# Loads of x and of the first weights issued behind the jump, and two steps put ahead of decay products on even cores

## The chip, the cores and the metric

The kernel runs on the eight NeuronCores of one Trainium2 chip. Each core has five engines that run side by side and meet through semaphores: the TensorE (matrix products), the VectorE, the ScalarE, GpSimd and the Sync engine. Here GpSimd and Sync mostly issue transfers (DMAs), which are carried out by the 16 transfer engines of the core. The metric is the device time of the slowest core in microseconds (us). The two executed programs, one for even and one for odd cores, lie in one instruction stream per engine: each engine reads the number of its core and branches.

## What is computed

One hybrid decoder layer over x (4 sequences of 2048 tokens, width 2048): a norm, one input projection that feeds a retention head group and an SSD (Mamba-2) head group, one output projection with residual, a norm, a squared-ReLU MLP with residual and a last norm. The part that matters here is the SSD group:

```python
xbc = silu(causal_depthwise_conv(xbc, conv_w, conv_b))     # conv steps
xs, bm, cm = split(xbc)
dt = softplus(dt + dt_bias)
L = exp(where(causal, a_cs[l] - a_cs[s], -inf))            # decay between tokens of a chunk
cb = einsum('bnlgk,bnsgk->bnlsg', cc, bc)
y_diag = einsum('bnlsg,bnlsge,bnsgep->bnlgep', cb, L, xc)  # inside the chunk
...                                                        # states of the chunks and y_off
y_ssd = (y_diag + y_off + d_skip * xs) * silu(z)           # z: the gate product
y_ssd = y_ssd * rsqrt(mean(y_ssd ** 2) + EPS) * ssd_norm_w
```

## The kernel before

**Split.** Each pair of cores takes one sequence. The even core takes the first 1104 tokens (9 chunks of 128), the odd core the other 944, for which it first works out the state that the 1104 tokens leave (its prefix: NX = 9 more tiles of x). Scan and projections come first, the MLP after, which is the longer part.

**Order.** Nothing is scheduled at run time. `ORDER` lists, for even cores (0) and odd cores (1), the steps of the TensorE, ScalarE and VectorE one after the other. A step of the TensorE's list is `name.unit.chunk...@bank`: the number behind @ is the bank of PSUM (of 8) that it writes. An engine works through its own list in order; before a step it waits for the semaphores of what it needs. `Banks.take` adds one wait: the reader of what was last in that bank. The steps of this study:
- `norm.i`: the ScalarE squares tile i of x (L1538) and takes the root, the VectorE scales it (L1968). `T.i`: transposes on the TensorE (L1053).
- `v0.i`: the product of tile i with w_v0 (L1065).
- `conv.S.u.k`: one of six convolution products of unit u (16 matmuls, L1121). The ScalarE takes the first tap (L1574), the VectorE the others (L2029, L2032), and the VectorE's last one frees the bank.
- `L.u.c.q@b`: four matmuls (L1190) that lay out the decay of chunk c for four heads; the ScalarE takes eight heads' exponential in two steps of four activations (L1669).
- `tX.u.c`: five transposes (L1208, L1209), copied by the ScalarE (L1683). `z.u.c`: the gate product (16 matmuls, L1220), read by the ScalarE (L1693).
- `M.u.c`: the VectorE's product of decay and CB (L2153), which `Yd.u.c` (L1248 on) needs. `S`, `Yo`, `CB`: single matmuls of the state, the output from the state, and C times B.

The ScalarE's list, which the change leaves alone, has around this place:

```python
conv.S.1.4 dtM.3 silu.S.1.3 tX.0.0 z.0.0 silu.S.1.4 tX.0.1 L.0.0.0 L.0.0.1 L.0.1.0 S.0.0 L.0.1.1 L.0.2.0 tX.0.2
L.0.2.1 gate.0.0 S.0.1 conv.S.1.5 z.0.1 z.0.2
```

**Transfers.** Sync issues x0 and the small constants ahead of the jump, in `first_loads_sync`. GpSimd issues x1, x2 and the weight w_v0 in `first_loads_gpsimd`, also ahead of it. Behind the jump `gpsimd_program` goes on with weight(1) (w_xs on even cores, w_b on odd ones), x3, x4 and the rest, mostly without waits. `branch` reads the core's number (L496) and jumps (L497): the odd program lies right behind the jump, the even one far behind that.

Of the kernel before, what the change touches and what calls it, by code (L numbers as in the profile page):

```python
# [7 lines left out]
F32 = mybir.dt.float32  # L8
BF16 = mybir.dt.bfloat16
# [13 lines left out]
POS_CST, POS_SLOT = 0, 4992  # L23
POS_X = [166080, 174272, 190592]
# [19 lines left out]
            T.4.1@6 conv.S.0.2@7 conv.S.0.3@0 v0.4@1 T.5.0@3 T.5.1@4 T.6.0@5 T.6.1@6 v0.5@7 T.7.0@2 T.7.1@3 v0.6@1  # L44
            conv.S.0.4@4 conv.S.0.5@5 T.8.0@7 T.8.1@6 conv.S.1.0@0 v0.7@1 v0.8@2 conv.S.1.1@3 conv.S.1.2@7 CB.0.0@6 tX.0.0@4
            z.0.0@5 Yo.0.0@1 dtS.0@0 dtG.0@2 dtG.1@3 dtG.2@7 conv.S.1.3@2 CB.0.1@3 conv.S.1.4@7 L.0.0.0@0 L.0.0.1@6 L.0.1.0@3
            L.0.1.1@2 L.0.2.0@4 L.0.2.1@5 tX.0.1@7 conv.S.1.5@1 S.0.0@7 z.0.1@0 Yd.0.0@7 Yo.0.1@6 S.0.1@3 CB.0.2@2 tX.0.2@7
            z.0.2@3 Yd.0.1@4 Yo.0.2@2 conv.S.2.0@7 Yd.0.2@5 L.1.3.0@6 S.0.2@4 conv.S.2.1@0 L.1.3.1@3 L.1.4.0@1 L.1.4.1@2 L.1.5.0@4
            L.1.5.1@5 conv.S.2.2@6 CB.1.3@7 tX.1.3@3 z.1.3@7 Yo.1.3@1 conv.S.2.3@3 Yd.1.3@2 S.1.3@1 CB.1.4@4 conv.S.2.4@0 tX.1.4@5
            conv.S.2.5@2 z.1.4@1 Yo.1.4@4 Yd.1.4@5 S.1.4@6 CB.1.5@7 tX.1.5@3 z.1.5@1 Yo.1.5@0 conv.S.3.0@6 L.2.6.0@3 S.1.5@4  # L50
            conv.S.3.1@7 Yd.1.5@5 L.2.6.1@1 L.2.7.0@2 L.2.7.1@0 L.2.8.0@4 L.2.8.1@3 conv.S.3.2@6 CB.2.6@5 tX.2.6@1 z.2.6@2
# [442 lines left out]
def branch(engine, first, second):  # L494

    second_core = engine.partition_id() % 2  # L496
    with engine.If(second_core):  # L497
        second(engine)
    with engine.Else():
        first(engine)  # L500


def build_program():
    nc = bass.Bass("TRN2", target_bir_lowering=False, dynamic_dma_scratch_size=8192)

    def din(name, shape):
        return nc.dram_tensor(name, shape, F32, kind="ExternalInput").ap()

    io = {
        "x": din("x", [SEQ, D]),  # L510
        "xT": din("xT", [16, 128, SEQ]),
        "w_k": din("w_k", [4, 128, 4096]),
        "w_q": din("w_q", [4, 128, 4096]),
        "w_v": din("w_v", [3, 128, 4096]),
        "w_g0": din("w_g0", [128, 4096]),
        "w_vg": din("w_vg", [6, 128, 4096]),
        "w_v0": din("w_v0", [128, 16 * 272]),
        "w_xs": din("w_xs", [4, 128, 4096]),
        "w_b": din("w_b", [2, 128, 2048]),
        "w_bc": din("w_bc", [2, 128, 4096]),  # L520
        "w_z": din("w_z", [4, 128, 4096]),
        "w_out": din("w_out", [8, 128, 4096]),
        "w_up": din("w_up", [32, 128, 4096]),
        "w_down": din("w_down", [8, 128, 4, 4096]),
        "cst": din("cst", [128, C_END]),
        "cstb": din("cstb", [128, B_END]),
        "rope_p": din("rope_p", [128, 2, NCP * 128]),
        "rope_m": din("rope_m", [128, 2, SEQ]),
        "nfwb": din("nfwb", [128, 2048]),
        "y": nc.dram_tensor("y", [16, 128, FIRST], F32, kind="ExternalOutput").ap(),  # L530
        "y_turned": nc.dram_tensor("y_turned", [384, 2048], F32, kind="ExternalOutput").ap(),
    }
    es = contextlib.ExitStack()
    arena = es.enter_context(nc.sbuf_tensor("arena", [128, ARENA], U8))
    psum = es.enter_context(nc.psum_tensor("psum", [128, 4096], F32))
    sems = {}

    def sem(name):
        if name not in sems:
            sems[name] = es.enter_context(nc.semaphore(name))  # L540
        return sems[name]

    def place(p, n, dt):
        return arena[:, p:p + n * SIZE[dt]].bitcast(dt)

    def first_loads_sync(q):
        q.dma_start(out=place(POS_X[0], 2048, F32), in_=io["x"][0:128, :]).then_inc(sem("x_in0"), 16)
        q.dma_start(out=place(POS_CST, C_SMALL, F32), in_=io["cst"][:, 0:C_SMALL]).then_inc(sem("cst_in"), 16)

    def first_loads_gpsimd(g):  # L550
        for i in (1, 2):
            g.dma_start(out=place(POS_X[i], 2048, F32), in_=io["x"][i * 128:i * 128 + 128, :]).then_inc(sem(f"x_in{i}"), 16)
        g.dma_start(out=place(POS_SLOT, 16 * 272, BF16), in_=io["w_v0"]).then_inc(sem("slot_in0"), 16)

    parts = [core_program(io, arena, psum, sem, core) for core in range(2)]
    with nc.Block() as block:
        block.tensor(lambda e: branch(e, parts[0][0], parts[1][0]))
        block.scalar(lambda e: branch(e, parts[0][1], parts[1][1]))
        block.vector(lambda e: branch(e, parts[0][2], parts[1][2]))
        block.gpsimd(lambda e: (first_loads_gpsimd(e), branch(e, parts[0][3], parts[1][3])))  # L560
        block.sync(lambda e: (first_loads_sync(e), branch(e, parts[0][4], parts[1][4])))
    es.close()
    return nc


def core_program(io, arena, psum, sem, core):
# [1933 lines left out]
    def gpsimd_program(g):  # L2500
        w = Waits(g)

        def weight(n):
            name, src, shp = plan[n]
            landed = slots.claim(w, name)
            g.dma_start(out=at(slotpos[slots.at(name)[0]], shp, BF16).rearrange("p a b -> p (a b)"), in_=src).then_inc(landed, 16)

        def load_x(i):
            g.dma_start(out=xst[i][0:size(i)], in_=io["x"][i * 128:i * 128 + size(i), :]).then_inc(x_in[i], 16)
# [7 lines left out]
        def decay_heads():  # L2517
            g.dma_start(out=SEL.rearrange("p h n -> p (h n)"), in_=io["cstb"][:, B_SEL:B_END]).then_inc(sel_in, 16)

        slots.claim(w, "v0")  # L2520
        weight(1)
        load_x(3)
        load_x(4)
# [231 lines left out]
```

## Time and profile before

| | us |
|---|---|
| median of 3 runs | 1538.36 |
| lowest and highest of them | 1537.82, 1646.15 |
| the profiled execution | 1538.37 |
| span of its slowest core (5) | 1536.8 |
| spans of the eight cores | 1532.7 to 1536.8 |
| TensorE busy with matmuls, core 5 | 1498.9 (98%) |
| VectorE, ScalarE, GpSimd busy | 1071.2, 456.9, 102.2 |

The span runs from the first to the last instruction of a core; the time adds what lies around it. PE is the TensorE's matmuls, PEld its loads of weights, DVE the VectorE, ACT the ScalarE, POOL GpSimd, SP the Sync engine; a q behind a name is the engine's sequencer. PEclk is the clock granted to the TensorE, 1.00 for 2.4 GHz and 0.50 for 1.2 GHz. Idle time of an engine costs only where the chain to the end goes through it.

### The profile page before, as it was taken

Reading aid. Unit: us, or ns where it says so; the run is one execution under the profiler, and the core shown is the slowest. Engines: PE = TensorE matmul, PEld = TensorE weight load, DVE = VectorE, ACT = ScalarE, POOL = GpSimd, SP = SyncE. Lnnn points to the kernel's source line nnn. Section 1 sums busy time; section 2 is a strip of 40 time slices with the busy share of each in tenths; the row PEclk is TensorE's granted clock in tenths of the full one; section 3 lists DMA queues with packets and bytes.
Section 4 is the critical chain, followed back from the end, with each engine's and each line's share of the span. In section 5 each row is a group of like instructions: output and inputs, shape, how many; then the busy total and the mean of one; then the engine's idle time right before and its main releaser. Section 6 shows DMA issues by size and latency. Waiting matters only on the chain.

```text
span 1536.8 us, 28941 instructions; the slowest of 8 cores (1532.7 to 1536.8 us)
## 1 busy us (share of the span) xinstructions
PE 1498.9 (98%) x10338; PEld 961.6 (63%) x10338; DVE 1071.2 (70%) x2188; ACT 456.9 (30%) x967; POOL 102.2 (7%) x165
## 2 busy tenths in 40 slices
PE   4999999999999999999999999999999999999997
PEld 3788888766667566669984444444444444444476
DVE  4678665888887565564698876776677667787546
ACT  4542332688763222222332100210021002200243
POOL 2000000000000000000000000000000000000060
PEclk9999999999999999999999999999999999999999
DMA  9963441524154353277316466556655765566656
GB/s 234 240 157 79 109 83 29 99 33 105 25 90 83 68 93 56 56 145 225 57 29 110 72 95 108 93 88 90 109 89 83 96 112 93 82 95 101 106 106 186
DMA packets 44293, 154.08 MB, mean 100 GB/s; under 512 B 3216, under 2 KB 28080, under 8 KB 32112
## 3 DMA queue, kind: packets, MB, share of 16 engines
q0 software_dynamic: 34064, 124.98, 47.6%
q1 hardware_dynamic: 9936, 26.90, 5.3%
q8 instruction: 87, 1.43, 0.4%
q14 instruction: 62, 0.51, 0.1%
q10 hardware_dynamic: 144, 0.26, 0.0%
HBM read 260.39 MB, written 7.73 MB: 174 GB/s over the span
## 4 chain that ended last, share of the span: by engine, by line
PE 90%; DVE 3%; DMA 3%; issue 2%; ACT 0%; POOL 0%; POOLq 0%; DVEq 0%; ACTq 0%; SPq 0%
PE psum L1450 41%; PE psum L1121 9%; PE psum L1273 7%; PE psum L1075 6%; PE psum L1385 6%; PE psum L1308 5%; DMA arena<-x 3%; PE psum L1220 3%; PE psum L1478 2%; PE psum L1501 1%; PE psum L1065 1%; PE psum L1302 1%; PE psum L1406 1%; PE psum L1504 1%; DVE arena L2378 1%
## 5 line engine op out<-in xcount | busy, mean ns | idle before, releaser
L1450 PE MATMUL psum<-arena 128*128 128x472 bf16 x3304 | 659.3, 362 | 1.5 <-DVE arena L2378 1.4
L1450 PEld LDWEIGHTS psum<-arena 128*128 128x128 bf16 x3304 | 322.9, 98 | 337.2 <-issue 4.1
L2442 DVE TENSOR_TENSOR arena<-arena,psum 128x472 f32<-128x472 f32 x224 | 144.3, 645 | 76.5 <-PE psum L1450 71.1
L1121 PE MATMUL psum<-arena 128*128 128x372 bf16 (+3 forms) x1056 | 163.2, 308 | 0.1
L2378 DVE TENSOR_TENSOR arena<-arena,psum 128x472 f32<-128x472 f32 x155 | 99.8, 644 | 81.2 <-PE psum L1450 76.0
L1121 PEld LDWEIGHTS psum<-arena 128*128 128x128 bf16 x1056 | 100.9, 97 | 48.5 <-issue 0.5
L1850 ACT ACTIVATE arena<-psum 128x472 f32<-128x472 f32 x31 | 17.5, 564 | 356.0 <-PE psum L1450 353.3
L1075 PE MATMUL psum<-arena 128*128 128x256 bf16 (+1 forms) x1008 | 115.4, 273 | 0.0
L1273 PE MATMUL psum<-arena 128*128 128x256 bf16 (+2 forms) x768 | 109.0, 297 | 0.2 <-ACT arena L1683 0.2
L1075 PEld LDWEIGHTS psum<-arena 128*128 128x128 bf16 (+1 forms) x1008 | 99.1, 100 | 11.2
L1385 PE MATMUL psum<-arena 128*128 128x236 bf16 x1024 | 104.1, 264 | 0.0
L1385 PEld LDWEIGHTS psum<-arena 128*128 128x128 bf16 x1024 | 100.0, 98 | 3.6 <-issue 0.2
L2029 DVE SCALAR_TENSOR_TENSOR arena<-psum,arena 128x368 f32<-128x368 f32 (+3 forms) x132 | 74.9, 567 | 29.8 <-ACT arena L1574 22.8
L1273 PEld LDWEIGHTS psum<-arena 128*128 128x128 bf16 x768 | 74.0, 98 | 26.4 <-issue 0.4
L1308 PE MATMUL psum<-arena 128*128 128x512 bf16 (+1 forms) x384 | 86.4, 379 | 0.0
L1861 ACT ACTIVATE arena<-psum 128x472 f32<-128x472 f32 x31 | 17.5, 564 | 174.5 <-PE psum L1450 174.5
L1308 PEld LDWEIGHTS psum<-arena 128*128 128x128 bf16 (+1 forms) x384 | 37.3, 98 | 41.4 <-issue 0.4
L1574 ACT ACTIVATE arena<-psum,arena 128x368 f32<-128x368 f32 (+3 forms) x66 | 41.7, 634 | 62.2 <-PE psum L1121 61.9
L1220 PE MATMUL psum<-arena 128*128 128x512 bf16 (+1 forms) x256 | 57.7, 379 | 0.0
L2302 DVE TENSOR_TENSOR arena<-arena,psum 128x236 f32<-128x236 f32 x64 | 25.2, 397 | 35.2 <-PE psum L1385 35.1
L2387 DVE SCALAR_TENSOR_TENSOR arena<-arena 128x472 bf16<-128x472 f32 x67 | 43.6, 650 | 7.7 <-DVE arena L2378 0.9
L1804 ACT ACTIVATE arena<-arena 128x236 f32<-128x236 f32 x64 | 25.3, 399 | 76.9 <-DVE arena L2302 76.8
(227 smaller groups left out, 1789.2 us busy)
## 6 DMA issues: line engine op xcount, KB each, us to landing
arena<-w_up POOLq DMA_DIRECT2D x32, 1024.0 KB, 8.5
arena<-w_down POOLq DMA_DIRECT2D x32, 896.0 KB, 9.2
arena<-x SPq DMA_DIRECT2D x8, 1024.0 KB, 6.4
arena<-w_xs POOLq DMA_DIRECT2D x8, 1024.0 KB, 11.2
arena<-w_k POOLq DMA_DIRECT2D x8, 1024.0 KB, 12.7
arena<-w_out POOLq DMA_DIRECT2D x8, 1024.0 KB, 11.5
arena<-xT SPq DMA_DIRECT2D x16, 472.0 KB, 13.4
arena<-x POOLq DMA_DIRECT2D x7, 1024.0 KB, 19.6
```

What stands on the lines that cost most here:

```text
L1075: m = t.matmul(bank(b)[0:size(i), j * 256:(j + 1) * 256], lhsT=xnP[:, dc, xs(i)], rhs=W(wname)[:, dc, :], start=dc == 0, stop=dc == 15)
L1121: m = t.matmul(bank(b, n + 4), lhsT=W(wname)[:, dc, co:co + 128], rhs=xn[:, dc, t0:t0 + n + 4], start=dc == 0, stop=dc == 15)
L1220: m = t.matmul(bank(b)[0:own(c)], lhsT=xnM[:, dc, xs(NX + c)], rhs=W(f"z{g}{dc // 8}")[:, dc % 8, :], start=dc == 0, stop=dc == 15)
L1273: m = t.matmul(bank(b, n), lhsT=W(name)[:, dc, a * 128:(a + 1) * 128], rhs=xnM[:, dc, t0:t0 + n], start=dc == 0, stop=dc == 15)
L1308: m = t.matmul(bank(b)[0:own(c)], lhsT=xnM[:, dc, xs(NX + c)], rhs=W(f"vg{h}{dc // 8}")[:, dc % 8, :], start=dc == 0, stop=dc == 15)
L1385: m = t.matmul(bank(b, LATE[bl][1]), lhsT=W(f"o{2 * (d // 4) + fc // 8}")[:, fc % 8, (d % 4) * 128:(d % 4 + 1) * 128], rhs=mixT[fc // 8][: ...
L1450: m = t.matmul(bank(b, nt), lhsT=left(wn, p)[:, k, :], rhs=x, start=first and k == 0, stop=k == tiles - 1, skip_group_check=not first)
L1574: a.activation(out=acc[k % 4][:, 0:n], in_=bank(b)[:, 4:4 + n], func=AF.Identity, scale=cw[:, 3, ch:ch + 1], bias=cb[:, ch:ch + 1]).then_i ...
L2029: v.scalar_tensor_tensor(out=o, in0=p[:, 1 + j:1 + j + n], scalar=cw[:, j, ch:ch + 1], in1=o, op0=ALU.mult, op1=ALU.add).then_inc(v_step, 1)
L2378: v.tensor_tensor(out=out, in0=a, in1=product(n, p), op=ALU.add).then_inc(mlp_v_ok, 1)
L2387: v.scalar_tensor_tensor(out=spread(n, U[k, j]), in0=x, scalar=0.0, in1=x, op0=ALU.max, op1=ALU.mult).then_inc(mlp_v_ok, 1)
L2442: v.tensor_tensor(out=o, in0=o, in1=product(n, p), op=ALU.subtract if p in (3, 4) else ALU.add).then_inc(mlp_v_ok, 1)
```

## The change

Two edits.

**Loads.** `first_loads_gpsimd` goes. Its three transfers (x1, x2 and w_v0) are now the first of `gpsimd_program`, behind the jump, on even and odd cores alike; `weight(0)` issues w_v0 into the same place with the same semaphore. What Sync issues ahead of the jump stays.

**Order on even cores.** On the TensorE conv.S.1.5 and z.0.1 move from behind tX.0.1 to ahead of it, and the two decay products L.0.2.0 and L.0.2.1 move behind it; S.0.0 comes between the two. Banks change with it: conv.S.1.5 from 1 to 4, z.0.1 from 0 to 5, L.0.2.0 from 4 to 1, L.0.2.1 from 5 to 0, Yd.0.1 from 4 to 1. The lists of the ScalarE and VectorE are as before.

```diff
-            L.0.1.1@2 L.0.2.0@4 L.0.2.1@5 tX.0.1@7 conv.S.1.5@1 S.0.0@7 z.0.1@0 Yd.0.0@7 Yo.0.1@6 S.0.1@3 CB.0.2@2 tX.0.2@7
-            z.0.2@3 Yd.0.1@4 Yo.0.2@2 conv.S.2.0@7 Yd.0.2@5 L.1.3.0@6 S.0.2@4 conv.S.2.1@0 L.1.3.1@3 L.1.4.0@1 L.1.4.1@2 L.1.5.0@4
+            L.0.1.1@2 conv.S.1.5@4 z.0.1@5 tX.0.1@7 L.0.2.0@1 S.0.0@7 L.0.2.1@0 Yd.0.0@7 Yo.0.1@6 S.0.1@3 CB.0.2@2 tX.0.2@7
+            z.0.2@3 Yd.0.1@1 Yo.0.2@2 conv.S.2.0@7 Yd.0.2@5 L.1.3.0@6 S.0.2@4 conv.S.2.1@0 L.1.3.1@3 L.1.4.0@1 L.1.4.1@2 L.1.5.0@4
...
-    def first_loads_gpsimd(g):
-        for i in (1, 2):
-            g.dma_start(out=place(POS_X[i], 2048, F32), in_=io["x"][i * 128:i * 128 + 128, :]).then_inc(sem(f"x_in{i}"), 16)
-        g.dma_start(out=place(POS_SLOT, 16 * 272, BF16), in_=io["w_v0"]).then_inc(sem("slot_in0"), 16)
...
-        block.gpsimd(lambda e: (first_loads_gpsimd(e), branch(e, parts[0][3], parts[1][3])))
+        block.gpsimd(lambda e: branch(e, parts[0][3], parts[1][3]))
...
-        slots.claim(w, "v0")
+        load_x(1)
+        load_x(2)
+        weight(0)
         weight(1)
         load_x(3)
         load_x(4)
```

## Rows read from the trace of the kernel before

**Rows 1.** The spans of the cores.
```profile
core 4: 1535.1 us, clock 0.994
core 5: 1536.8 us, clock 0.996
```
**Rows 2.** Stretches of core 4: length, busy us per engine, PEclk, DMA share, GB/s.
```profile
96.00:104.00 8.00, 1.96 (x23) 1.31 (x21) 5.97 (x15) 5.30 (x9) 0.00 (x0) 0.90 0.00 1
104.00:109.00 5.00, 5.00 (x24) 2.81 (x23) 1.08 (x2) 4.02 (x11) 0.00 (x0) 0.50 0.00 0
```
**Rows 3.** Order of time, core 4, 84 to 118: start, us, engine, line, operation, idle before.
```profile
93.69 2.79 PE L1121 MATMUL psum<-arena 128*128 128x388 bf16 x16
...
101.24 0.38 PE L1190 MATMUL psum<-arena 128*128 128x128 bf16 x4 [3.67 <-DVE arena L2032]
...
103.72 1.07 PE L1190 MATMUL psum<-arena 128*128 128x128 bf16 x8 [2.10 <-ACT arena L1683]
...
104.59 0.63 PE L1208 MATMUL psum<-arena 128*128 128x128 bf16 x4
...
105.12 4.78 PE L1121 MATMUL psum<-arena 128*128 128x388 bf16 x16
105.43 0.70 ACT L1683 ACTIVATE arena<-psum 128x640 bf16<-128x640 bf16 x1 [0.95 <-PE psum L1209]
...
106.15 1.28 ACT L1669 ACT_TABLE_LOAD   x1
...
107.44 3.20 ACT L1669 ACTIVATE arena<-psum,arena 128x128 f32<-128x128 f32 x12
...
109.95 3.62 PE L1220 MATMUL psum<-arena 128*128 128x512 bf16 x16
...
111.43 1.22 DVE L2153 SCALAR_TENSOR_TENSOR arena<-arena 128x1024 bf16<-128x1024 f32 x1
...
113.40 0.22 PE L1248 MATMUL psum<-arena 128*128 128x128 bf16 x1
```
**Rows 4.** Order of time, core 4, the start.
```profile
1.59 1.24 POOL L552 DMA_DIRECT2D arena<-x  x2 [0.89 <-POOLq L504]
...
13.93 0.26 DVE L2481 MEMSET arena<- 128x240 f32 x1 [13.93 <-issue]
...
18.27 0.53 POOL L2506 DMA_DIRECT2D arena<-w_xs  x1 [14.90 <-issue]
```
**Rows 5.** Order of time, core 5, the start.
```profile
11.26 0.53 POOL L2506 DMA_DIRECT2D arena<-w_b  x1 [7.89 <-issue]
```
**Rows 6.** L497 on core 4, start of the span: ns, then first and last start.
```profile
L497 DVEq COMPARE_BRANCH  x1: 72/72/72, 5.0 to 5.0; - x1
...
L497 POOLq COMPARE_BRANCH  x1: 45/45/45, 11.3 to 11.3; - x1
```
**Rows 7.** L497 on core 5, start of the span.
```profile
L497 POOLq COMPARE_BRANCH  x1: 40/40/40, 10.7 to 10.7; - x1
```
**Rows 8.** DMA queues of core 4, 2 to 6 us: packets, MB, share of 16 engines.
```profile
q1 hardware_dynamic: 124, 0.99, 93.3%
```
**Rows 9.** DMA queues of core 4, 6 to 11 us.
```profile
q0 software_dynamic: 106, 0.87, 64.5%
```
**Rows 10.** DMA issues of core 5, the first 2 us: size, us to landing.
```profile
arena<-x SPq DMA_DIRECT2D x1, 1024.0 KB, 5.8
arena<-x POOLq DMA_DIRECT2D x1, 1024.0 KB, 10.3
```
**Rows 11.** DMA issue of x1 on core 4.
```profile
arena<-x POOLq DMA_DIRECT2D x1, 1024.0 KB, 11.8
```
**Rows 12.** Order of time, core 4: GpSimd issues x3 at 18.79.
```profile
18.79 1.16 POOL L2509 DMA_DIRECT2D arena<-x  x1
```
**Rows 13.** DMA issue of x3 on core 4, us to landing.
```profile
arena<-x POOLq DMA_DIRECT2D x1, 1024.0 KB, 15.0
```
**Rows 14.** Order of time, core 4, ScalarE: the square of x3.
```profile
35.26 1.91 ACT L1538 ACTIVATE arena<-arena 128x2048 bf16<-128x2048 f32 x1
```

## The prediction

> **What bounds the kernel now.** I read the spans of the cores first. The time is that of the slowest core, an odd one: core 5, 1536.8 us. The slowest even core, core 4, ends 1.7 us earlier [rows 1]. The profiled execution took 1538.37 us, 1.6 us more than its span; the median of the runs is 1538.36 us, so span plus 1.6 us is what I forecast. Both kinds of core are bound by the TensorE once their inputs are there, so what the start loses or gains is carried to the end unless a later hole takes it up. An even core has 1.7 us to lose before it sets the time; an odd core has nothing.
>
> Then the stretches of core 4. Its one weak place after the start is 96 to 104 us, with 1.96 us of TensorE work in 8, followed by 5 us at a granted clock of 0.50, the lower level of 1.2 GHz [rows 2]. The order of time names two stalls there: 3.67 us ended by L2032 on the VectorE (taps of a convolution, bank 2) and 2.10 us ended by L1683 on the ScalarE (the copy of tX.0.0, bank 4) [rows 3].
>
> **The swap on even cores.** I follow the banks, as a step waits for the last reader of its bank.
> - L.0.1.1@2 stays first and still waits until 101.24 for bank 2 [rows 3]. That stall stays.
> - conv.S.1.5 now comes next, in bank 4, where L.0.2.0 stood. Bank 4 is free only when the ScalarE has copied tX.0.0. So the 2.10 us stall stays too; only its owner changes, and work starts at 103.72 as before [rows 3].
> - The work moved ahead is long. The convolution took 4.78 us, mostly at the lower clock, against 2.79 at the full one; the gate product takes 3.62 [rows 3]. From 103.72: convolution to 108.5, gate product (its first half microsecond at the lower clock) to 112.4. Then come the transposes tX.0.1, which started at 104.59 before, to 112.9 [rows 3].
> - What is queued behind them: the ScalarE's own order is untouched, and has tX.0.1 ahead of L.0.0.0. It copies tX.0.1 (0.70, to 113.7), loads the exponential's table (1.28, to 115.0) and does the eight activations of L.0.0.0 and L.0.0.1 (12 took 3.20, so 2.13, to 117.1). The VectorE multiplies M.0.0 (1.22, to 118.4), and Yd.0.0 may start at 118.5. It started at 113.40 [rows 3]. **Cost: 5.1 us.**
> - The rest of the edit doesn't shorten this. S.0.0 waits in bank 7 for the copy of tX.0.1, L.0.2.1 now waits in bank 0 for the activations of L.0.0.0, and the decay product L.0.2.0 between them is short (four matmuls took 0.38 [rows 3]). What follows Yd.0.0 keeps its old distance, as the ScalarE's L.0.1.1 ends 2 to 3 us after L.0.0.1. Before, the convolution and the gate product hid this same ScalarE chain; now nothing stands beside it.
>
> The bounds of this term: if convolution and gate product ran at the full clock, their end would be 110.0 and Yd.0.0 2.7 us late. If what follows slips by one more copy and one more product, the cost is 7.0. I take 5.1.
>
> **Clock.** In the new hole from 112.9 to 118.5 the TensorE has about 1.1 us of work (S.0.0 and two decay products). Before, 1.96 us of work in 8 came ahead of the lower clock: 1.6 us of it in 96 to 104 (mean 0.90) and all of 104 to 109 [rows 2]. At that clock the convolution lost 2.0 us in 4.78 [rows 3], 0.42 for each. A second such stretch costs 0 if it doesn't come or falls into the hole, 2.8 for 6.6 us of dense work. I take the middle, 1.4.
>
> **The loads of x1, x2 and w_v0** move on GpSimd's queue from ahead of the jump to behind it, on all cores, and w_xs or w_b, x3 and the rest stay behind them in the old order.
> - Today GpSimd issues them at 1.59, and its code behind the jump issues at 18.27 on core 4 [rows 4], at 11.26 on core 5 [rows 5]. Each engine first reads the core's number. The VectorE is at its compare at 5.0, GpSimd, whose reads come behind its three issues, at 11.3 [rows 6]. With nothing ahead of them I give GpSimd the VectorE's 5.0.
> - **Odd cores.** On core 5 GpSimd issues 0.5 us after its compare (10.7 to 11.26 [rows 5, 7]), so x1 is issued at 5.5, or, with the reads 1.6 quicker, as they may be with fewer transfers about, at 3.9. It loses less than that looks. From 2 to 6 us the transfer engines move the Sync queue's x0 alone, at 93% of their time [rows 8]; GpSimd's queue has its share from 6 to 11 [rows 9], though it was asked at 1.59. x1 took 10.3 us to land, to 11.9; x0, with nothing ahead of it, took 5.8 [rows 10]. At 5.8 to 7.3 from issue to landing (the upper end is an estimate, 1.5 for x0's tail) x1 is there at 9.7 to 12.8: 2.2 earlier to 0.9 later. The volume ahead of it is the same, so I take 0.
> - **Even cores.** The jump is far. The VectorE compares at 5.0 and starts at 13.93, 8.9 us later [rows 4, 6]. I take off 4.6 of the 5 us from 6 to 11, in which x1 and x2 fill the engines (64.5%) [rows 9]: all engines start near 9.3, GpSimd too. x1 lands 5.8 to 7.3 us later, at 15.1 to 16.6, where it landed at 13.4 (11.8 after 1.59) [rows 4, 11]. The whole line of loads shifts by 1.7 to 3.2, say 2.4. Its cover is thin: x3, issued at 18.79 and landed 15.0 later, at 33.8, is used at 35.26 [rows 12 to 14]. So the first steps come some 4 us sooner, and that is lost again by x3. Net 2.4 less 1.5 of cover: **0.9 us later**, between 1 earlier and 3 later.
>
> The Trainium skill says in "DMA: Bandwidth & Descriptors", section "Queues, rings and completion order", that a transfer engine goes round its queues and drains a whole packet of one before it turns to the next. The trace agrees as far as x1 moves only when x0 has. By that rule a fetch of code waits for one transfer ahead of it and not for all three; then less than 4.6 us comes off, and the even cores drift toward the slow rival below.
>
> **Sum.** Even: 1535.1 + 5.1 + 0.9 + 1.4 = 1542.5. Odd: 1536.8 + 0. The even cores become the slowest, and 1542.5 + 1.6 gives **1544.1 us**, 0.4% over the median. A measurement of this kernel tells about 2% (31 us) from no change, so all the cases lie within it.
>
> **Rivals.**
> - The swap is free, and the odd cores stay the bound. For it: before, the ScalarE copied tX.0.1 at 105.43 and Yd.0.0 came only at 113.40 [rows 3], 8 us with room in them. Against: the chain I added up has no room. Even at 1536, odd 1536.8, time 1538.4.
> - Faster: the early start wins. On odd cores x1 is there 2.2 us sooner and everything behind it too, 1534.6. On even ones the code comes so soon that the loads gain 2, and the swap costs its 2.7: 1535.8. With 1.6, 1537.4, and 1536.2 if the swap is free. It decides if GpSimd issues x1 before 4 us on odd cores and before 7 on even ones.
> - Slower: the loads come back late. GpSimd on even cores resumes at 11.4, x1 is 4.5 late, 3.0 after cover, and the second clock stretch costs its full 2.8: 1535.1 + 5.1 + 3.0 + 2.8 + 1.6 = 1547.6.
>
> **How the numbers follow.** Forecast (even cores bound, 1541 to 1546.5) 0.62; swap free 0.14; faster 0.10; slower 0.14. The range for 8 in 10 takes in the forecast, the free swap and most of the slow case: 1537.8 to 1548. Faster by over 2% 0.01, within 0.98, slower by over 2% 0.01: no case here has a price of 31 us.
>
> **What would show it.** The even cores have the longest spans. On them conv.S.1.5 starts right at the release by L1683; tX.0.1 comes 7 to 8 us later against L.0.1.1; Yd.0.0 waits for the VectorE's product, and L.0.2.1 for the ScalarE. GpSimd issues x1 at 4 to 5.5 on odd cores and 7.5 to 10 on even ones; the VectorE starts near 9 on even cores. I am wrong if Yd.0.0 follows L.0.1.1 (12.2 us apart now) by less than 15 us, or if an odd core is still the slowest.

## The result, and the profile of the changed kernel

| | before | changed |
|---|---|---|
| median, us | 1538.33 (6 runs) | 1546.17 (6 runs) |
| ratio, 95% interval | | 1.0054, 1.0042 to 1.0066 |
| profiled execution, us | 1538.37 | 1546.01 |

The changed kernel is 0.5% slower. The interval lies clear of 1, and all of it inside the 2% that counts as no change. Executions in which one die shows a lower clock count in the medians and not in the ratios.

The spans come first, to be read beside [rows 1].

```profile
core 2: 1544.4 us, clock 0.992
...
core 4: 1543.8 us, clock 0.992
core 5: 1531.5 us, clock 0.997
```

The even cores set the time now. Core 4 is 8.7 us longer and core 5 is 5.3 us shorter. These are single executions. Over the 6 executions of the changed kernel and 23 of the kernel before (those beside the runs of one part at a time, further on), the median span of the even cores goes from 1534.4 to 1544.0 us and that of the odd ones from 1535.4 to 1531.8.

**The place of the swap.** The order of time on core 4 answers to [rows 3]. Lines are five lower in the changed kernel: L1121 is L1116, L1190 is L1185, L1248 is L1243.

```profile
104.61 0.59 PE L1185 MATMUL psum<-arena 128*128 128x128 bf16 x4 [3.66 <-DVE arena L2027]
107.10 4.07 PE L1116 MATMUL psum<-arena 128*128 128x388 bf16 x16 [1.90 <-ACT arena L1678]
111.22 3.40 PE L1215 MATMUL psum<-arena 128*128 128x512 bf16 x15
114.46 0.39 PE L1203 MATMUL psum<-arena 128*128 128x128 bf16 x4
...
115.85 0.38 PE L1256 MATMUL psum<-arena 128*128 128x512 bf16 x1 [0.72 <-ACT arena L1678]
118.30 0.38 PE L1185 MATMUL psum<-arena 128*128 128x128 bf16 x4 [2.08 <-ACT arena L1664]
120.84 0.27 PE L1243 MATMUL psum<-arena 128*128 128x128 bf16 x1 [2.16 <-DVE arena L2148]
```

Both old stalls are still there (3.66 and 1.90 us). Between the transposes (L1203) and Yd.0.0 (L1243) there are three new ones, 4.96 us together. Each names a follower: the copy of tX.0.1 (L1678), the activations (L1664), the product M.0.0 (L2148). Before, Yd.0.0 came 12.16 us behind L.0.1.1 [rows 3], and now it comes 16.23 behind it. The ScalarE shows why: it sits idle for 7.15 us and then starts its chain 9.57 us later than before. Of that, 3.37 us is the late start of core 4 (L.0.1.1 comes at 104.61 instead of 101.24), and 6.2 is the swap.

```profile
115.00 0.70 ACT L1678 ACTIVATE arena<-psum 128x640 bf16<-128x640 bf16 x1 [7.15 <-PE psum L1204]
115.72 1.28 ACT L1664 ACT_TABLE_LOAD   x1
```

The stretches of core 4 stand against [rows 2]: length, then busy time of each engine, and PEclk third from the end.

```profile
104.00:109.00 5.00, 2.49 (x11) 1.24 (x12) 4.24 (x8) 3.29 (x5) 0.00 (x0) 0.50 0.01 2
...
114.00:119.00 5.00, 1.89 (x17) 1.02 (x15) 1.29 (x2) 3.97 (x10) 0.00 (x0) 1.00 0.00 0
119.00:127.00 8.00, 5.64 (x31) 3.15 (x33) 6.36 (x10) 6.55 (x23) 0.00 (x0) 0.57 0.01 2
```

The new hole (1.89 us of work in 5) is followed by a second stretch at the lower level of 1.2 GHz, with a mean of 0.57 over 119 to 127. A fixed mark behind all this is the next convolution, conv.S.2.0. It started at 120.20 before, 18.96 behind L.0.1.1, and starts at 129.76 now, 25.15 behind it. **On core 4 the swap costs 6.2 us: 4.1 until Yd.0.0, and 2.1 behind it, at the lower clock.**

Core 4 is the exception among the four even cores here. On the others, 0, 2 and 6, Yd.0.0 stands 17.5 to 17.8 us behind L.0.1.1 (12.0 to 12.2 before), and conv.S.2.0 25.4 to 25.8 (18.8 to 19.0 before). So there the swap costs 6.4 to 6.9 us: 5.3 to 5.7 until Yd.0.0, and only 1.1 to 1.2 behind it. The convolution makes the difference, as these rows of core 2 show: it takes 5.33 us, mostly at the lower clock, against 4.07 on core 4.

```profile
105.14 0.38 PE L1185 MATMUL psum<-arena 128*128 128x128 bf16 x4 [3.66 <-DVE arena L2027]
107.62 5.33 PE L1116 MATMUL psum<-arena 128*128 128x388 bf16 x16 [2.10 <-ACT arena L1678]
...
122.67 0.27 PE L1243 MATMUL psum<-arena 128*128 128x128 bf16 x1 [1.96 <-DVE arena L2148]
```

**The start.** The compares of L497 on core 4 answer to [rows 6].

```profile
L497 POOLq COMPARE_BRANCH  x1: 45/45/45, 4.6 to 4.6; - x1
...
L497 DVEq COMPARE_BRANCH  x1: 72/72/72, 5.3 to 5.3; - x1
```

The order of time of core 4's start answers to [rows 4].

```profile
9.62 0.26 DVE L2476 MEMSET arena<- 128x240 f32 x1 [9.62 <-issue]
...
11.66 1.25 POOL L2504 DMA_DIRECT2D arena<-x  x2 [10.95 <-issue]
```

The transfer of x1 on core 4, us from issue to landing, beside [rows 11]:

```profile
arena<-x POOLq DMA_DIRECT2D x1, 1024.0 KB, 6.1
```

On core 5, issue and landing of x1, beside [rows 5, 10]:

```profile
4.02 1.24 POOL L2504 DMA_DIRECT2D arena<-x  x2 [3.31 <-issue]
```

```profile
arena<-x POOLq DMA_DIRECT2D x1, 1024.0 KB, 7.5
```

On core 4 the VectorE does start near 9.3, as I had said. GpSimd doesn't: from its compare to its first issue 7.1 us pass, and on the other even cores 7.3 to 8.6. From 6 us on, when x0 is nearly through, almost nothing moves meanwhile. In the DMA queues of core 4 from 6 to 11 us, [rows 9] had 64.5% for q0; now q1's tail and the fetches of code are all there is.

```profile
q14 instruction: 7, 0.06, 9.9%
q1 hardware_dynamic: 148, 0.17, 9.6%
```

So x1 lands at 17.8 on core 4, where it landed at 13.4. How that reaches the TensorE is seen further on, not at x3. These are the ScalarE's square of x5, the transposes of x7 and x8 and the product with w_v0 behind them; the first fence is before, the second is after.

```profile
46.12 1.91 ACT L1538 ACTIVATE arena<-arena 128x2048 bf16<-128x2048 f32 x1 [2.53 <-DMA arena<-x]
...
58.81 1.05 PE L1053 MATMUL psum<-arena 128*128 128x128 bf16 x16 [2.23 <-DVE arena L1968]
...
62.57 1.05 PE L1053 MATMUL psum<-arena 128*128 128x128 bf16 x16 [0.50 <-DVE arena L1968]
63.78 2.01 PE L1065 MATMUL psum<-arena 128*128 128x272 bf16 x16 [0.15 <-ACT arena L1552]
```

```profile
50.33 1.91 ACT L1533 ACTIVATE arena<-arena 128x2048 bf16<-128x2048 f32 x1 [4.25 <-DMA arena<-x]
...
58.93 1.05 PE L1048 MATMUL psum<-arena 128*128 128x128 bf16 x16 [2.26 <-DVE arena L1963]
...
64.44 1.05 PE L1048 MATMUL psum<-arena 128*128 128x128 bf16 x16 [2.26 <-DVE arena L1963]
65.66 3.53 PE L1060 MATMUL psum<-arena 128*128 128x272 bf16 x16 [0.16 <-ACT arena L1547]
```

Up to 59 us the TensorE is level with before (58.93 against 58.81): the earlier start of its code pays for late tiles, x3's among them. (The square of x3 does wait for its DMA, 1.51 us, and comes at 37.75 instead of 35.26, but the TensorE doesn't lose by it.) The square of x5 waits for its DMA until 50.33 instead of 46.12. By x8 that has become 1.9 us on the TensorE (64.44 against 62.57). The product behind it then takes 3.53 instead of 2.01, since the granted clock is 0.57 over 65 to 69, where it was 1.00. So the start costs 1.9 and 1.5, **3.4 us** together, and L.0.1.1 comes at 104.61 instead of 101.24. The 1.5 isn't one lower stretch more than before. The kernel before had its own from 28 to 32 us (0.67, where the changed one has 1.00), and the loads alone, further on, have one in 44 to 52 (0.79) and none at 65 to 69, and still reach L.0.1.1 at 104.25.

One core of one execution is a thin base for 3.4, as the place of L.0.1.1 varies. In the seven kernels of this study that differ from the kernel before at most in orders that come into play later (four even cores each), it lies between 98.7 and 104.2, in the middle at 101.1. In the changed kernel and the loads alone it lies between 104.2 and 106.5, in the middle at 104.8. The difference of 3.7 agrees with 3.4.

With the swap's 6.2 the start's 3.4 make 9.6, as much as the median span of the even cores grew. The span of core 4 grew by 8.7 in the profiled execution. Where it has the other 0.9 back, behind conv.S.2.0, stays open.

### The profile page after: what moved, and what is told of

The parts are those of the page before. It is cut to its first block, busy times and chain, and to the rows that moved or that the text cites. A ratio compares the mean times of both kernels' runs of the same rounds, so it can differ in the third digit from the quotient of the medians.

```text
span 1544.4 us, 31770 instructions; the slowest of 8 cores (1530.7 to 1544.4 us)
## 1 busy us (share of the span) xinstructions
PE 1481.2 (96%) x11827; PEld 1120.0 (73%) x11860; DVE 1106.8 (72%) x2141; ACT 413.9 (27%) x883; POOL 112.8 (7%) x167
## 4 chain that ended last, share of the span: by engine, by line
PE 88%; DVE 4%; issue 3%; DMA 3%; ACT 1%; POOL 0%; DVEq 0%; POOLq 0%; ACTq 0%
PE psum L1445 47%; PE psum L1380 8%; PE psum L1268 8%; PE psum L1303 6%; PE psum L1116 5%; PE psum L1215 4%; DMA arena<-x 3%; PE psum L1473 3%; PE psum L1496 1%; DVE arena L2437 1%; PE psum L1297 1%; PE psum L1401 1%; PE psum L1499 1%; DVE arena L2373 1%; PE psum L1341 1%
## 5 line engine op out<-in xcount | busy, mean ns | idle before, releaser
L1445 PE MATMUL psum<-arena 128*128 128x276 bf16 x6608 | 781.5, 280 | 6.4 <-DVE arena L2437 5.2
L1445 PEld LDWEIGHTS psum<-arena 128*128 128x128 bf16 x6608 | 640.6, 97 | 146.9 <-issue 14.5
L2437 DVE TENSOR_TENSOR arena<-arena,psum 128x552 f32<-128x552 f32 x336 | 242.8, 726 | 43.9 <-PE psum L1445 37.6
L2373 DVE TENSOR_TENSOR arena<-arena,psum 128x552 f32<-128x552 f32 x155 | 112.8, 727 | 116.7 <-PE psum L1445 113.7
L1845 ACT ACTIVATE arena<-psum 128x552 f32<-128x552 f32 x31 | 19.6, 631 | 440.8 <-PE psum L1445 439.1
L1268 PE MATMUL psum<-arena 128*128 128x384 bf16 (+1 forms) x768 | 126.6, 319 | 0.0
L1380 PE MATMUL psum<-arena 128*128 128x276 bf16 x1024 | 122.8, 283 | 2.8 <-DVE arena L2287 2.8
L1380 PEld LDWEIGHTS psum<-arena 128*128 128x128 bf16 x1024 | 100.8, 99 | 24.4 <-issue 3.0
L1268 PEld LDWEIGHTS psum<-arena 128*128 128x128 bf16 x768 | 74.3, 98 | 40.4
L1116 PE MATMUL psum<-arena 128*128 128x388 bf16 (+1 forms) x576 | 98.4, 325 | 3.8 <-ACT arena L1678 2.1
L1116 PEld LDWEIGHTS psum<-arena 128*128 128x128 bf16 x576 | 55.6, 98 | 39.4 <-issue 6.6
L1303 PEld LDWEIGHTS psum<-arena 128*128 128x128 bf16 (+1 forms) x432 | 42.9, 100 | 45.5
L1856 ACT ACTIVATE arena<-psum 128x552 f32<-128x552 f32 x31 | 19.5, 630 | 207.4 <-PE psum L1445 207.4
L2382 DVE SCALAR_TENSOR_TENSOR arena<-arena 128x552 bf16<-128x552 f32 x69 | 50.6, 733 | 7.2
L1215 PEld LDWEIGHTS psum<-arena 128*128 128x128 bf16 (+1 forms) x288 | 28.3, 101 | 31.5 <-issue 1.9
L2024 DVE SCALAR_TENSOR_TENSOR arena<-psum,arena 128x384 f32<-128x384 f32 (+1 forms) x72 | 43.0, 597 | 9.7 <-ACT arena L1569 5.5
L2408 DVE TENSOR_TENSOR arena<-arena 128x552 bf16<-128x552 bf16 x112 | 45.4, 441 | 4.4
## 6 DMA issues: line engine op xcount, KB each, us to landing
arena<-xT SPq DMA_DIRECT2D x16, 552.0 KB, 13.4
```

Of the source, the lines that this page charges most:

```text
L1116: m = t.matmul(bank(b, n + 4), lhsT=W(wname)[:, dc, co:co + 128], rhs=xn[:, dc, t0:t0 + n + 4], start=dc == 0, stop=dc == 15)
L1215: m = t.matmul(bank(b)[0:own(c)], lhsT=xnM[:, dc, xs(NX + c)], rhs=W(f"z{g}{dc // 8}")[:, dc % 8, :], start=dc == 0, stop=dc == 15)
L1268: m = t.matmul(bank(b, n), lhsT=W(name)[:, dc, a * 128:(a + 1) * 128], rhs=xnM[:, dc, t0:t0 + n], start=dc == 0, stop=dc == 15)
L1303: m = t.matmul(bank(b)[0:own(c)], lhsT=xnM[:, dc, xs(NX + c)], rhs=W(f"vg{h}{dc // 8}")[:, dc % 8, :], start=dc == 0, stop=dc == 15)
L1380: m = t.matmul(bank(b, LATE[bl][1]), lhsT=W(f"o{2 * (d // 4) + fc // 8}")[:, fc % 8, (d % 4) * 128:(d % 4 + 1) * 128], rhs=mixT[fc // 8][: ...
L1445: m = t.matmul(bank(b, nt), lhsT=left(wn, p)[:, k, :], rhs=x, start=first and k == 0, stop=k == tiles - 1, skip_group_check=not first)
```

## The experiments

Each was timed beside runs of the kernel before on the same chip. Distances are on core 4: Yd.0.0 behind L.0.1.1, and conv.S.2.0 behind L.0.1.1. "Local cost" is the second distance less the 18.96 of before.

| kernel | median, us | ratio (interval) | Yd.0.0 | conv.S.2.0 | local cost |
|---|---|---|---|---|---|
| changed | 1546.17 | 1.0054 (1.0042 to 1.0066) | 16.23 | 25.15 | 6.2 |
| loads alone | 1540.97 | 1.0019 (1.0010 to 1.0028) | | | |
| swap alone | 1544.02 | 1.0039 (1.0025 to 1.0052) | 17.47 | 25.33 | 6.4 |
| even program near | 1543.49 | 1.0035 (1.0022 to 1.0048) | | | |
| number read first | 1537.89 | 0.9997 (0.9988 to 1.0007) | | | |
| swap, ScalarE's order | 1543.44 | 1.0027 (1.0017 to 1.0038) | 15.56 | 24.28 | 5.3 |
| transposes first | 1542.31 | 1.0015 (1.0006 to 1.0025) | 14.65 | 22.27 | 3.3 |
| ScalarE's order alone | 1539.40 | 1.0002 (0.9992 to 1.0011) | 11.94 | 18.74 | -0.2 |
| number first, transposes first | 1542.19 | 1.0018 (1.0008 to 1.0027) | | | |
| swap, both followers' orders | 1541.26 | 1.0018 (1.0009 to 1.0028) | 13.81 | 20.92 | 2.0 |
| transposes first, VectorE's order | 1538.28 | 1.0001 (0.9992 to 1.0010) | 12.67 | 19.79 | 0.8 |
| GpSimd's even program near | 1543.13 | 1.0032 (1.0020 to 1.0044) | | | |
| x1, x2 on Sync | 1539.49 | 1.0009 (0.9999 to 1.0019) | | | |

On the other even cores the local cost, against the same 18.96, is 6.5 to 6.8 for the changed kernel, 6.3 to 6.6 for the swap alone, 5.2 to 5.4 with the ScalarE's order, 2.6 to 3.2 with the transposes first, 2.0 to 2.3 with both followers' orders and 0.8 to 0.9 with the transposes first and the VectorE's order.

### One part at a time

**The loads alone** (the change with the old order on even cores).

```diff
-            L.0.1.1@2 conv.S.1.5@4 z.0.1@5 tX.0.1@7 L.0.2.0@1 S.0.0@7 L.0.2.1@0 Yd.0.0@7
+            L.0.1.1@2 L.0.2.0@4 L.0.2.1@5 tX.0.1@7 conv.S.1.5@1 S.0.0@7 z.0.1@0 Yd.0.0@7
```

> Only the loads moved; the TensorE's order is the old one. If the two edits add up as the trace of the changed kernel suggests, the even cores reach L.0.0.0 3.4 us later than before (100.1 against 96.8) and have no second loss, so their spans are 1535.1 + 3.4 = 1538.5 and the odd ones stay at 1531.5; time about 1540. If instead the swap only looked costly because the loads were late, the even spans stay near 1543 and the time near 1545.

**The swap alone** (the kernel before with the new order).

```diff
-            L.0.1.1@2 L.0.2.0@4 L.0.2.1@5 tX.0.1@7 conv.S.1.5@1 S.0.0@7 z.0.1@0 Yd.0.0@7
+            L.0.1.1@2 conv.S.1.5@4 z.0.1@5 tX.0.1@7 L.0.2.0@1 S.0.0@7 L.0.2.1@0 Yd.0.0@7
```

> Only the order of the TensorE on even cores changed; the loads are issued ahead of the jump as before. Theory (the ScalarE copies tX.0.1 ahead of the first decay activations, so Yd.0.0 waits for the whole chain, and a second stretch at 1.2 GHz follows): Yd.0.0 starts 17 us behind L.0.1.1 instead of 12.2, even spans 1535.1 + 5.3 = 1540.4, odd ones unchanged at 1536.8, time 1542. Rival (the swap is free, the even cores lost all by the late loads): time 1538.4.

The loads alone cost 0.19% (2.9 us), the swap alone 0.39% (6.0 us), both 0.54% (8.3 us): they nearly add up. With the loads alone the even cores end where expected (median 1538.4), but core 5 ends at 1534.5 us and not at 1531.5: a wait late in the kernel, shown in the last section, takes that much back. The swap's chain came out as it had been added up. These are core 4's rows of the swap alone; Yd.0.0 (L1248) is 17.47 behind L.0.1.1, where I had 17.3.

```profile
100.31 0.38 PE L1190 MATMUL psum<-arena 128*128 128x128 bf16 x4 [3.66 <-DVE arena L2032]
102.80 5.31 PE L1121 MATMUL psum<-arena 128*128 128x388 bf16 x16 [2.10 <-ACT arena L1683]
...
117.78 0.27 PE L1248 MATMUL psum<-arena 128*128 128x128 bf16 x1 [1.96 <-DVE arena L2153]
```

### Who holds Yd.0.0

My chain says that the ScalarE's work behind the transposes is what lost its cover. So I took that away first.

```diff
-            silu.S.1.4 tX.0.1 L.0.0.0 L.0.0.1 L.0.1.0 S.0.0
+            silu.S.1.4 L.0.0.0 L.0.0.1 tX.0.1 L.0.1.0 S.0.0
```

> The swap alone, and on even cores the ScalarE does the activations of L.0.0.0 and L.0.0.1 ahead of its copy of tX.0.1 instead of behind it. The swap alone took 1544.02 us (1.0039). Theory of the ScalarE's chain: what the swap costs is the copy of tX.0.1, the table load and the eight activations, which all stand behind the transposes that now come 8 us later. With the activations done while the convolution runs, only the copy, S.0.0 and the bank of the transposes are left ahead of Yd.0.0, so Yd.0.0 follows L.0.1.1 by 13 to 15 us instead of 17.5 and the time is 1540 to 1542 (1.001 to 1.002). Rival, the reordered TensorE work or its clock costs by itself: Yd.0.0 stays 17 us behind and the time stays 1543 to 1545.

The same edit without the swap:

> The kernel before with the ScalarE's new order alone (activations of L.0.0.0 and L.0.0.1 ahead of the copy of tX.0.1), TensorE's order untouched. It tells what the ScalarE's order is worth without the swap. Theory: Yd.0.0 stands behind the gate product there and not behind the ScalarE, so the time is that of before, 1537.5 to 1539. Rival, the ScalarE's order by itself gains or loses 2 us or more, and the run with both has to be read against this one: 1536 or 1541.

Without the swap the ScalarE's order does nothing (1.0002). With it only 1.1 of 6.4 us went. Yd.0.0 stood 15.56 us behind, between the 13 to 15 of the theory and the 17 of the rival, and the time, 1543.44, lay in the rival's range. The rows show a second chain.

```profile
108.77 2.17 ACT L1669 ACTIVATE arena<-psum,arena 128x128 f32<-128x128 f32 x8
...
117.10 0.69 DVE L2198 TENSOR_TENSOR arena<-arena,psum 128x512 f32<-128x512 f32 x1 [9.05 <-PE psum L1261]
117.70 0.68 DVE L2165 TENSOR_TENSOR arena<-arena 128x512 bf16<-128x512 bf16 x1
118.31 1.22 DVE L2153 SCALAR_TENSOR_TENSOR arena<-arena 128x1024 bf16<-128x1024 f32 x1
```

The activations are done at 110.9, during the convolution. But M.0.0 (L2153) stands behind the VectorE's S.0.0 (L2198) in its own list, and that waited 9.05 us for S.0.0 of the TensorE, which is behind the moved work. Next, the transposes alone were brought back ahead of the convolution.

```diff
-            L.0.1.1@2 conv.S.1.5@4 z.0.1@5 tX.0.1@7 L.0.2.0@1 S.0.0@7 L.0.2.1@0 Yd.0.0@7
+            L.0.1.1@2 tX.0.1@7 conv.S.1.5@4 z.0.1@5 L.0.2.0@1 S.0.0@7 L.0.2.1@0 Yd.0.0@7
```

> The loads as before; on even cores TensorE's order has tX.0.1 right behind L.0.1.1, then conv.S.1.5, z.0.1, L.0.2.0, S.0.0, L.0.2.1. So the convolution and the gate product still stand ahead of the two decay products, but not ahead of the transposes. Theory of the ScalarE's chain: the chain starts at its old moment (near 105.4) and is hidden beside convolution and gate product again; Yd.0.0 follows L.0.1.1 by 12 to 13.5 us and the time is 1538 to 1539.5. Rival, it is the two decay products behind the long work that cost (their own activations come late, and what follows Yd waits for them): the time is 1541 to 1544 here too.

The local cost halves to 3.3, and again 2.56 us of wait for L2153 are left in front of Yd.0.0: I had forgotten the VectorE's order here too. The theory had Yd.0.0 at 12 to 13.5 us and missed it (14.65). The median, 1542.3, lies in the rival's range, but for another reason than the rival's: what is left is the wait for M.0.0. (The kernel before took 1539.2 in that set, so the ratio is 1.0015.) The third edit takes the VectorE's order away, on top of either.

```diff
-            Yo.0.0 tX.0.0 SD.0.0 S.0.0 tX.0.1 M.0.0 SD.0.1 Yd.0.0
+            Yo.0.0 tX.0.0 SD.0.0 M.0.0 S.0.0 tX.0.1 SD.0.1 Yd.0.0
```

> The swap alone with both followers reordered on even cores: the ScalarE does the activations of L.0.0.0 and L.0.0.1 ahead of its copy of tX.0.1 (as in the run with the ScalarE's order), and the VectorE makes M.0.0 ahead of its S.0.0 and tX.0.1 instead of behind them. With the ScalarE's order alone, Yd.0.0 stood 15.6 us behind L.0.1.1, with 2.56 us of wait for the VectorE. Theory of a second chain (VectorE's S.0.0, tX.0.1 and M.0.0 in order, 0.69 + 0.68 + 1.22): M.0.0 is done near the end of the activations, during the convolution, and Yd.0.0 follows L.0.1.1 by 13 to 13.8 us (its tX.0.1 input has still to be made by the VectorE behind the transposes); the time is 1540 to 1541.5. Rival, nothing but the place of the transposes counts: Yd.0.0 waits for the VectorE's tX.0.1 instead and the time stays 1542.5 to 1543.5.

> TensorE's order with the transposes tX.0.1 right behind L.0.1.1 and then convolution and gate product (that alone 1542.31, 1.0015, with 2.56 us of wait for the VectorE in front of Yd.0.0), and the VectorE making M.0.0 ahead of its S.0.0 and tX.0.1. Theory of the VectorE's order: what is left of the swap's cost there is that the VectorE sits behind S.0.0, which comes 8 us later than before, with M.0.0 queued behind it. With M.0.0 ahead of it, only one VectorE operation (0.68, tX.0.1) stands behind S.0.0: the wait falls from 2.56 to 1.3 or less, Yd.0.0 follows L.0.1.1 by 12.3 to 13.4, time 1539 to 1540.5. Rival, the wait stays because tX.0.1 and S.0.0 are what Yd.0.0 needs: 1541.5 to 1543.

Both as the chain says: the wait for M.0.0 goes, and Yd.0.0 stands at 13.81 and 12.67 (13 to 13.8 and 12.3 to 13.4 expected). With the transposes first, the time is that of before (1.0001), below the 1539 to 1540.5 expected, although 0.8 us of local cost is left and convolution and gate product still stand ahead of both decay products. These are its rows in order of time, and then its stretches.

```profile
103.18 0.38 PE L1190 MATMUL psum<-arena 128*128 128x128 bf16 x4 [3.66 <-DVE arena L2032]
...
115.85 0.22 PE L1248 MATMUL psum<-arena 128*128 128x128 bf16 x1 [0.72 <-DVE arena L2198]
```

```profile
114.00:119.00 5.00, 3.62 (x37) 2.19 (x36) 3.70 (x7) 2.97 (x10) 0.00 (x0) 1.00 0.02 3
119.00:127.00 8.00, 7.90 (x72) 5.12 (x73) 7.43 (x12) 6.93 (x15) 0.00 (x0) 1.00 0.00 0
```

The clock mostly follows the hole. On core 4 the TensorE was held in front of Yd.0.0, behind the long work, for 4.96 us in the changed kernel, 4.76 in the swap alone, 3.28 with the ScalarE's order and 2.56 with the transposes first, and a second stretch at the lower level came each time, as on the other even cores. In the two with the VectorE's order (1.44 and 0.72) it came on no even core. But it isn't a matter of the wait alone. With number and transposes first, core 6 is held 2.56 us in front of Yd.0.0 as well and has no second stretch; its first one ended sooner, near 105. These two stretches of core 4 from 119 to 126 us, with the ScalarE's order and with both, show the difference.

```profile
119.00:126.00 7.00, 6.08 (x33) 3.21 (x34) 5.64 (x10) 4.45 (x16) 0.00 (x0) 0.55 0.01 2
```

```profile
119.00:126.00 7.00, 6.95 (x69) 4.78 (x69) 6.43 (x11) 5.91 (x13) 0.00 (x0) 1.00 0.00 0
```

### Who holds the start

**The even program right behind the jump**, on all engines, with the loads of the change and the old order.

```diff
-    second_core = engine.partition_id() % 2
-    with engine.If(second_core):
-        second(engine)
+    first_core = (engine.partition_id() + 1) % 2
+    with engine.If(first_core):
+        first(engine)
     with engine.Else():
-        first(engine)
+        second(engine)
```

> Loads behind the jump, old order, and the two programs change places: the even one lies right behind the jump, the odd one far behind. Theory (what costs is the way to the far code, 6.7 to 7.1 us for GpSimd, whatever moves on the transfer engines, and the cores nearby run their loads quicker while the far ones move nothing): the even cores issue x1 near 4 us and gain 3 to 5 us, to 1530 to 1532; the odd ones issue x1 near 11.7 and lose some 3 to 6 us against 1536.8, so 1540 to 1543; time 1542 to 1545. Rival (the far jump hurts even cores by their own code, not by distance): the even spans stay near 1538.5 and the odd ones near 1531.5.

**The same for GpSimd alone**; the other engines keep the odd program near.

> The loads edit with the old order, and GpSimd's program for even cores right behind its jump (its odd one far), while the other four engines keep the odd program near. Theory that GpSimd's own distance sets the start: even cores issue x1 near 5, land it near 11.5 and end at 1529 to 1532; odd cores issue it near 11, and end at 1538 to 1541; the time is 1540 to 1543, as with all engines changed over (1543.49). If the fetches of five engines share one way, GpSimd's far way on an odd core, where the four others fetch nothing far, takes 2 to 4 us from its compare and not 7, and odd cores end near 1536. Rival, the far code of the VectorE and ScalarE sets the start of even cores: they stay at 1536 to 1538 and odd cores at 1534 to 1536.

These are the spans of the first and then of the second.

```profile
core 4: 1530.8 us, clock 0.995
core 5: 1541.6 us, clock 0.997
```

```profile
core 4: 1530.2 us, clock 0.995
core 5: 1541.0 us, clock 0.997
```

The roles change over, and as much with GpSimd alone: whose GpSimd has the near program gains and the other loses. Against the loads alone (1537.2 and 1534.5 us) core 4 gains 6.4 and 7.0, and core 5 loses 7.1 and 6.5. The even cores gain all the same with their VectorE and ScalarE far. So it is GpSimd's own way to its code that sets the start, not that of the VectorE or ScalarE. And it isn't shared with the other engines' fetches. On core 5 of the second kernel, where GpSimd alone has far to go, the way still takes 7.3 us from compare to issue, so my guess of 2 to 4 was wrong.

```profile
L505 POOLq COMPARE_BRANCH  x1: 45/45/45, 4.8 to 4.8; - x1
```

```profile
12.07 1.24 POOL L2512 DMA_DIRECT2D arena<-x  x2 [11.37 <-issue]
```

**GpSimd reads the core's number first**, then issues x1, x2 and w_v0 on all cores, then jumps; old order.

```diff
     second_core = engine.partition_id() % 2
+    if ahead:
+        ahead(engine)
     with engine.If(second_core):
```

> Old order; GpSimd reads the core's number first, then issues x1, x2 and w_v0 on all cores, then jumps. All cores ask for x1 at about 4 us, and none sits with idle transfer engines. Theory A (the odd cores of the changed kernel gained 5.3 us because x1 to x5 had the memory to themselves while the even cores moved nothing from 8 to 13 us): here the even cores move data again, and the odd spans come back to 1535 or more; time 1537 to 1539. Theory B (the odd cores gained because GpSimd got through the jump at 3.4 us instead of 10.7, or because nothing shared the engines with x0): the odd spans stay near 1532, the even ones are 1535 or less; time 1535 to 1537.

**Sync issues x1 and x2** behind x0 and the constants, ahead of its jump; GpSimd issues nothing ahead of its own.

```diff
+        for i in (1, 2):
+            q.dma_start(out=place(POS_X[i], 2048, F32), in_=io["x"][i * 128:i * 128 + 128, :]).then_inc(sem(f"x_in{i}"), 16)
```

> Candidate for a version that beats both kernels, with the old order: the Sync queue issues x1 and x2 ahead of the jump, right behind x0 and the constants, and GpSimd issues nothing ahead of its own jump, so it goes to its code at once and issues w_v0 first there. Theory (what costs in the change is that x1 waits for GpSimd's 7 us way to the far code; what costs in the kernel before is that GpSimd's first issues hold up its way to the jump, so that everything from w_xs on is issued at 18 us): x1 lands near 12 to 13.5 as before on even cores, GpSimd issues w_v0 near 11.7 on even and 4 on odd cores, x3 lands 2 to 5 us sooner than before on both; even cores end at 1531 to 1534, odd ones at 1532 to 1535.5; the time is 1535 to 1537.5. Rival, x1 and x2 on the Sync queue hold up the fetches of code by as much as on GpSimd's (jumps later than in the change by 4 us or more, GpSimd on even cores at 15 or later): 1537.5 to 1539, no better than before.

With the number first, the time is that of before (0.9997), and theory A holds: the odd cores are back at 1534.5 to 1535.7, though their GpSimd issues early, while core 4 gains (1530.1; the median of the even cores is 1532.5, for 1534.4). With x1 and x2 on Sync the rival held in the main: no better than before, and at 1539.49 just above its range. Core 4's GpSimd jumps early, at 5.2, but its way to the code takes 11.4 us instead of 7.1 while x1 and x2 move on Sync's queue.

```profile
16.61 0.71 POOL L2503 DMA_DIRECT2D arena<-w_v  x1 [15.90 <-issue]
```

**Number first and transposes first**, together, as a candidate:

> Candidate for a version that beats both: TensorE's order with the transposes first, and GpSimd reading the core's number ahead of its three load issues, all ahead of the jump (that alone took 1537.89, 0.9997). If the order has something to give (the transposes fill the hole in front of L1683's release, and the two decay products come no later than needed), 1536 to 1537.5; if the two edits only add up to nothing, 1538 to 1539.

It wasn't one (1.0018): the transposes' order still had the VectorE's chain, found only afterwards. No version beat the kernel before by more than its interval.

## Why the prediction was nearly right, and where it was not

The forecast was 1544.1 and the median is 1546.17, inside the range; even cores bound, as said. The 2.1 us between them are mainly one term, the loads. By its steps:

- **Even cores become the slowest: right.** 1544.4 against 1531.9 at most for the odd ones. The 1.7 us of room that I gave the even cores were those of one execution, though: in 14 of the 23 executions of the kernel before named above, an even core was already the slowest.
- **The stalls stay, L1683's with another owner: right**, 3.66 and 1.90.
- **The swap costs 5.1: right.** It measured 5.3 in the swap alone (17.47 against 12.16) and 5.3 to 5.7 on three of the four even cores of the changed kernel. Core 4 has 4.1, because more of its convolution ran at the upper clock. What I left out is that the VectorE's list is a chain of its own: I had M.0.0 behind the ScalarE, and it was also behind S.0.0. It moved nothing here, because the ScalarE's chain ends later still (the VectorE waited 1.75 us more for it in the swap alone), but three experiments missed by it.
- **The clock's 1.4: near.** Behind Yd.0.0 the lower stretch cost 1.1 in the swap alone (7.86 us to conv.S.2.0, against 6.80) and 1.1 to 1.2 on those three cores, and 2.1 on core 4, where it fell on dense work (119 to 127). No row told between 0 and 2.8, and I took the middle, so that it is near is partly luck. The two terms make 6.5, and 6.2 to 6.9 was measured.
- **The loads on even cores, 0.9: wrong, 3.4.** This is the step that failed: "all engines start near 9.3, GpSimd too." The VectorE did, at 9.62, but GpSimd took 7.1 us to its code with the transfer engines nearly idle for most of them, so x1 was issued at 11.66. The 7.0 us between 11.3 and 18.27 stood in [rows 4] and [rows 6], and I took the VectorE's 8.9 and its 4.6 of traffic in its place. With my 5.0 for the compare and the 7.0 of the rows, x1 would have been issued at 12.0 and landed at 17.8 to 19.3, 4.4 to 5.9 late. It was issued at 11.66 and landed 4.4 late. From issue to landing I was right on core 4 (6.1, for 5.8 to 7.3). I was right too that x3 comes late (its square by 2.5 us), but the TensorE loses nothing there; it loses at x5 and behind, where I had no row.
- **The loads on odd cores, 0: wrong, -5.3, and of no consequence.** GpSimd issued x1 at 4.02 and it landed at 11.5, inside what I said (0.4 before the 11.9 of before), though 7.5 from issue to landing is more than my 7.3; but everything behind it came sooner. The -5.3 is core 5 in one execution; the medians of the odd spans are 3.6 apart. The stretches of core 5 from 8 to 13 us, before and after, show what I didn't count.

```profile
8.00:13.00 5.00, 1.80 (x16) 1.63 (x16) 1.51 (x2) 2.52 (x5) 1.74 (x4) 1.00 0.98 281
```

```profile
8.00:13.00 5.00, 1.86 (x16) 1.63 (x16) 1.29 (x1) 2.63 (x5) 3.16 (x7) 1.00 0.98 361
```

The transfer engines are as busy (0.98), and move 361 GB/s instead of 281. What differs is the even core of the pair, which moves 289 GB/s in those 5 us before and 10 now. With the number read first, where the even core loads early again, core 5 has 275 GB/s there and ends only 2.3 us before its old span. The kernels with GpSimd's even program near are the other way round: the odd core of each pair is the late one, and now the even one moves more, as core 4 does with GpSimd's alone near (core 5 moves 2 GB/s there).

```profile
8.00:13.00 5.00, 0.00 (x0) 0.00 (x0) 3.29 (x9) 3.41 (x5) 1.78 (x4) 1.00 1.06 395
```

Over all cores, the early core of a pair has 357 to 403 GB/s in those 5 us in the four kernels where the other one is late (changed, loads alone, and the two with a near even program), and each has 275 to 342 in three where both are early (before, swap alone, number first). That fits a limit that the two cores share. The transfers of a core aren't the same ones in all of these kernels, so the limit itself is argued and not shown. The Trainium skill, in "HBM Reference", section "Specifications (TRN2)", says that the two cores of a domain share its bandwidth, some 358 GB/s for each when both stream and about 425 for one alone; the direction is that of the rows, and each level of this start lies below its counterpart.

The Trainium skill's "Runtime: NRT & Kernel Launch", section "Instruction fetch mechanics", says that a taken branch whose target isn't in the window of code already fetched forces a fetch before the engine can go on. The rows agree: 0.6 us from compare to issue for the near program (3.4 to 4.02), 7.1 for the far one.

What I drew from the Trainium skill's "DMA: Bandwidth & Descriptors", section "Queues, rings and completion order", doesn't follow from it. By that rule a transfer engine takes its queues in turn, a packet at a time. So x0 and x1 would share the engines as soon as both are queued, and a fetch would wait for a packet, not for a whole transfer. That x1 moves only when x0 has is no support for it. Nor is the traffic alone what GpSimd's way depends on: it took 7.0 us in the kernel before, with the engines full from 11.30 to 18.27 (247 GB/s on core 4), and 7.1 in the changed one.

The free swap and the faster case were ruled out by the even spans. Of the slow case, to which I gave 0.14, the loads are what happened: GpSimd resumes at 11.66 (it had 11.4), x1 is 4.4 late (4.5), and the cost is 3.4 (3.0). Its clock of 2.8 didn't come.

## What to carry to other kernels

When a step is moved behind long work, go through the list of every engine that follows it, not only the one that reads it: each keeps its own order, and a short step late in one list can hold back a ready one. Here a new place for the transposes and one for M.0.0 took away all but 0.8 us of the cost of a swap that still moved the long work ahead, and nothing was left of it in the time. Price a jump by each engine's own rows; one engine's time to far code says nothing about another's. And look for a late transfer at every later consumer, since an early cover only says where it doesn't show yet.

## What the runs showed of the hardware

- **GpSimd's way to far code.** On the even cores it took 6.8 to 7.3 us before, with the transfer engines full, and 7.1 to 8.6 in the changed kernel, with little moving; on the odd cores 7.3 to 8.4 with only GpSimd far. With x1 and x2 moving on Sync's queue it took 11.4 to 12.0. The VectorE's way took 4.3 to 4.7 in the changed kernel (5.3 to 9.62 on core 4) and 7.6 to 8.9 before. Why the two engines differ, and why only the VectorE's way was longer before, stays open.
- **A core moved more while its neighbour was quiet:** 361 GB/s on core 5 against 281 and 275 at nearly the same busy share, and 395 on core 4 in the reverse case (above). That they share a limit is not shown.
- **A later wait that came and went.** With the loads alone and with the swap alone, all four odd cores wait for w_down between 1473 and 1485 us; before and in the changed kernel none does. These are core 5's rows of the loads alone and of the changed kernel.

```profile
1478.63 7.62 PE L1473 MATMUL psum<-arena 128*128 128x344 bf16 x60 [2.41 <-DMA arena<-w_down]
```

```profile
1464.84 17.34 PE L1473 MATMUL psum<-arena 128*128 128x344 bf16 x124
```

With the loads alone it takes back some 3 us of what core 5 gained at the start (1534.5 against 1531.5). The start doesn't decide it: in the swap alone the odd cores run the program and the start of before. What does was not tested.
